# Expert weights of four and five blocks held ahead, and the last tile's router before its row transposes

## What was changed

More buffers hold expert weights ahead. The constant tables (rope, mix_c, mix_p, inv_p, win, fwd_p, feat) are laid into one tensor of two weight units, which become down buffers (the first in both layers, the second in layer 1 alone); those that layer 1 needs again are loaded anew at the end of layer 0. The projection's ring units 4 and 5 are a gate/up buffer, parts of yT are down buffers, parts of hT a gate/up buffer. Layer 0 then holds four blocks' gate/up and down before block 0, and afterwards turns over three of the four; layer 1 holds and turns over five. Two blocks' gate/up (and the first down tiles, three in layer 1, one in layer 0) are issued when the Hyena stage has ended, before the output projection. The router's scratch moves from yT to work. The last tile's router runs ahead of the transposes of its rows, its modulation ahead of the choice of experts for the tile before, and the slot weights are computed after the first block's gate/up instead of ahead of it. The filter work for layer 1 begins two blocks later (blocks 4 to 26 instead of 2 to 24). The diff, without the lines that only follow from these:

```diff
@@ -124,13 +124,14 @@
         fwd_s = sb("fwd_s", [P, 4, LS])
         inv_s = sb("inv_s", [P, 4, LS])
         mix_s = sb("mix_s", [P, 4, LS])
-        fwd_p = sb("fwd_p", [P, 1, 2 * LP])
-        inv_p = sb("inv_p", [P, 2, LP])
-        mix_p = sb("mix_p", [P, 1, 2 * LP])
-        mix_c = sb("mix_c", [P, 2, CH])
-        feat = sb("feat", [EMB, T])
-        win = sb("win", [P, NT, CH])
-        rope = sb("rope", [P, 2, LS])
+        tables = sb("tables", [P, 2 * UNIT + P])
+        rope = at(tables, 0, 2, LS)
+        mix_c = at(tables, 1024, 2, CH)
+        mix_p = at(tables, 1536, 1, 2 * LP)
+        inv_p = at(tables, 1792, 2, LP)
+        win = at(tables, UNIT, NT, CH)
+        fwd_p = at(tables, UNIT + 1280, 1, 2 * LP)
+        feat = tables[0:EMB, UNIT + 1536:UNIT + 1536 + T]
         sq = sb("sq", [P, 6, P])
         ident, ones, mean_c, tri, mask_l, mask_r = [sq[:, i, :] for i in range(6)]
         iota_ = sb("iota", [P, P + 2 * TOPK * NT + 2 * NE + 1])
@@ -228,8 +229,8 @@
         g1b = at(work, 0, 2, D)
         rtmp = at(work, 3072, 2, HALF)
         htok = at(work, 4096, 2, D)
-        g2h = at(yflat, 3072, 2, HALF)
-        geff = at(yflat, 4096, SLOTS, HALF)
+        g2h_l = [at(yflat, 3072, 2, HALF), at(yflat, 4096, 2, HALF)]
+        geff_l = [at(yflat, 4096, SLOTS, HALF), at(work, 4736, SLOTS, HALF)]
 
         xg = at(work, 0, SLOTS, HALF)
@@ -241,21 +242,22 @@
         nfb = at(hflat, 2 * UNIT, D)
         units = [ring[:, i, :] for i in range(6)] + [v.rearrange("p q t -> p (q t)") for v in (inv_s, mix_s, fwd_s)] \
             + [hflat[:, i * UNIT:(i + 1) * UNIT] for i in range(2)]
-        gu_units = [[(0, 1), (3, 4), (6, 7)], [(0, 1), (3, 4), (6, 7), (9, 10)]]
-        dn_units = [[2, 5], [2, 5, 8]]
+        units += [tables[:, i * UNIT:(i + 1) * UNIT] for i in range(2)] + [yflat[:, i * UNIT:(i + 1) * UNIT] for i in range(2)]
+        gu_units = [[(6, 7), (4, 5), (0, 1), (9, 10)], [(6, 7), (4, 5), (0, 1), (2, 3), (9, 10)]]
+        dn_units = [[11, 2, 3, 13], [8, 11, 12, 13, 14]]
 
         R = [0]
 
         def rt(*dims):
             o = R[0]
             R[0] += int(np.prod(dims))
-            return at(yflat, o, *dims)
+            return at(work, 3072 + o, *dims)
 
         lg = at(work, 7680, NT, 36)
         oh_slot = at(work, 7168, 2, TOPK, P)
         oh_entry = at(work, 7860, 2, 2, TOPK, NE)
         oh_rank = at(work, 8116, TOPK, NE)
-        kept_slot = at(work, 6144, 2 * NT, P)
+        kept_slot = at(work, 4736, 2 * NT, P)
         R[0] = 0
         route = sb("route", [P, 1000])
 
...
@@ -504,32 +506,33 @@
...
                 + 16 * l * apos[32:40].count(j % 4)
 
-        def uses(l, slots, q, n):
-            return len([i for i in range(n) if i % len(slots[l]) == q])
-
-        def gu_slot(l, n):
-            return n % len(gu_units[l])
-
-        def dn_slot(l, n):
-            return n % len(dn_units[l])
+        def slot_of(l, n):
+            return n % 5 if l else n if n < 4 else (n - 4) % 3
+
+        def slot_before(l, n):
+            return n - 5 if l else n - 4 if n < 7 else n - 3
+
+        def uses(l, q, n):
+            return len([i for i in range(n) if slot_of(l, i) == q])
 
...
@@ -721,34 +725,44 @@
                 gate = io["exp_gate"].rearrange("l e (p k) f -> (l e) p (k f)", k=KC)
                 up = io["exp_up"].rearrange("l e (p k) f -> (l e) p (k f)", k=KC)
                 down = io["exp_down"].rearrange("l e (p k) f -> (l e) p (k f)", k=2)
-                ahead_g, ahead_d = len(gu_units[l]), len(dn_units[l])
                 sp.wait_ge(hy_inv, nth(l, hy_inv, 4))
                 sp.wait_ge(a_used, 32 + 16 * l)
+                sp.wait_ge(hy_zn, nth(l, hy_zn, 4))
+                for q in range(2):
+                    sp.wait_ge(w_full[q], w_count(l, OUT_U + q))
+                gate_up_next(0)
+                down_next(0)
+                gate_up_next(1)
+                if l:
+                    down_next(1)
+                    down_next(2)
+                sp.wait_ge(wo_mm, nth(l, wo_mm, 10))
                 gate_up_next(2)
                 if l:
+                    gate_up_next(3)
+                else:
+                    down_next(1)
                     down_next(2)
-                sp.wait_ge(wo_mm, nth(l, wo_mm, 10))
-                gate_up_next(0)
-                down_next(0)
                 gates_out(l, 1)
-                gate_up_next(1)
-                down_next(1)
                 sp.wait_ge(gate_out, nth(l, gate_out, 64))
                 for h in range(2):
                     src = G_dram[l, 1:2, :, h, :].to_broadcast([BR, 2, HALF])
-                    sp.dma_start(g2h[BR * h:BR * h + BR, :, :], src).then_inc(gate_in, 16)
+                    sp.dma_start(g2h_l[l][BR * h:BR * h + BR, :, :], src).then_inc(gate_in, 16)
+                sp.wait_ge(hs_mm, nth(l, hs_mm, 10))
+                sp.wait_ge(ro_mm, nth(l, ro_mm, 5))
+                gate_up_next(3 + l)
+                for q in range(SLOTS):
+                    sp.wait_ge(xg_in[q], nth(l, xg_in[q], 16))
+                down_next(3)
                 if l:
-                    sp.wait_ge(hs_mm, nth(l, hs_mm, 10))
-                    sp.wait_ge(ro_mm, nth(l, ro_mm, 5))
-                    gate_up_next(3)
-                for n in range(NSTAT + SLOTS - ahead_d):
-                    if n + ahead_d == NSTAT and l > 0:
+                    down_next(4)
+                for n in range(4 + l, NSTAT + SLOTS):
+                    if n == NSTAT and l > 0:
                         sp.wait_ge(over_clear, l)
-                    if n + ahead_g < NSTAT + SLOTS:
-                        sp.wait_ge(g_mm, nth(l, g_mm, n + 1))
-                        gate_up_next(n + ahead_g)
-                    sp.wait_ge(y_mm, nth(l, y_mm, n + 1))
-                    down_next(n + ahead_d)
+                    sp.wait_ge(g_mm, nth(l, g_mm, slot_before(l, n) + 1))
+                    gate_up_next(n)
+                    sp.wait_ge(y_mm, nth(l, y_mm, slot_before(l, n) + 1))
+                    down_next(n)
                 sp.wait_ge(ro_tab, l + 1)
                 turns = sp.value_load(nturn[0:1, 0:1], min_val=SLOTS, max_val=(NBLK - NSTAT) // SLOTS)
                 with sp.Fori(1, turns) as j:
@@ -779,6 +793,8 @@
                     in_unit(l + 1, 1)
                     ada_piece(36)
                     ada_piece(37)
+                    for dst, name in ((rope, "rope"), (mix_c, "mix_c"), (mix_p, "mix_p"), (inv_p, "inv_p")):
+                        table(dst, name, tab_in)
                 if l + 1 < DEPTH:
                     sp.wait_ge(over_done, 4 * (l + 1))
                     sp.sem_clear(over_range)
@@ -1367,25 +1383,25 @@
                 pe.wait_ge(ro_lg, nth(l, ro_lg, NT - 1))
                 columns_of_x(l, 1, NT - 1, (4, 1))
                 ranks(NT - 2)
-                pe.wait_ge(h_act, norm_event(l, 1, NT))
-                pe.wait_ge(h_dve, norm_event(l, 1, NT))
+                router(NT - 1)
                 pe.wait_ge(hs_ev, nth(l, hs_ev, 2 * (NT - 1)))
                 rows_of_h(NT - 1)
-                router(NT - 1)
                 entries(NT - 2)
                 ranks(NT - 1)
                 entries(NT - 1)
                 pe.wait_ge(x_mid, nth(l, x_mid, 20))
                 mm(ps[:, 4, 96:96 + NE], ones, before[:, NT, :], start=True, stop=True).then_inc(ro_wm, 1)
-                pe.wait_ge(ro_w, l + 1)
-                for q in range(2):
-                    for t in range(NT - 1):
-                        mm(ps[:, 4, 0:NE], kept_slot[:, q * NT + t, :], ohw[:, q * NT + t, :],
-                           start=(q + t == 0), stop=(q * NT + t == 2 * NT - 2))
-                for q in range(2):
-                    last = mm(ps[:, 4, NE:2 * NE], kept_slot[:, q * NT + NT - 1, :], ohw[:, q * NT + NT - 1, :],
-                              start=(q == 0), stop=(q == 1))
-                last.then_inc(ro_wm, 1)
+                def slot_weights():
+
+                    pe.wait_ge(ro_w, l + 1)
+                    for q in range(2):
+                        for t in range(NT - 1):
+                            mm(ps[:, 4, 0:NE], kept_slot[:, q * NT + t, :], ohw[:, q * NT + t, :],
+                               start=(q + t == 0), stop=(q * NT + t == 2 * NT - 2))
+                    for q in range(2):
+                        last = mm(ps[:, 4, NE:2 * NE], kept_slot[:, q * NT + NT - 1, :], ohw[:, q * NT + NT - 1, :],
+                                  start=(q == 0), stop=(q == 1))
+                    last.then_inc(ro_wm, 1)
 
                 def rows_in(s):
 
...
@@ -1426,23 +1442,23 @@
                     pe.wait_ge(gu_sem(l, n), gu_count(l, n))
                     gate_up(s, n).then_inc(g_mm, 1)
                     if l + 1 < DEPTH:
-                        if n == 2:
+                        if n == 4:
                             filter_first(l + 1)
-                        elif n == 4:
+                        elif n == 6:
...
@@ -1457,6 +1473,8 @@
```

(124 more changed lines are left out.)

## The computation

```python
def hier_moe(h, rc_w, rc_b, rf_w, rf_b, e_gate, e_up, e_down):
    ...
    lc = (t @ rc_w + rc_b).astype(jnp.float32)
    pc = jax.nn.softmax(lc, axis=-1)
    grp = lax.top_k(lc, 1)[1][:, 0]            # 1 of 4 groups
    ...
    top_l, top_i = lax.top_k(lf[rows, grp], TOP_K)   # 2 of its 8 experts
    gw = jax.nn.softmax(top_l, axis=-1) * pg[:, None]
    ...
    def run(args):
        tok, e = args
        xb = t[tok]
        return (jax.nn.silu(xb @ e_gate[e]) * (xb @ e_up[e])) @ e_down[e]
    ...
```

## Where the time went without the edit

| | us |
|---|---|
| median of 3 runs | 1504.18 (1501.71 to 1509.85) |
| the profiled execution | 1504.9 |
| its span in the trace | 1503.1 |
| TensorE busy in the span | 1267.5 (84%) |
| VectorE busy | 695.3 (46%) |
| ScalarE busy | 330.4 (22%) |
| GpSimd busy | 261.8 (17%) |

### Its profile

One profiled execution on the slowest core, in us unless ns is written; L12 is line 12 of the kernel. 1 busy time (PEld: TensorE's weight loads), 2 busy tenths in 40 slices (PEclk: granted clock), 3 DMA queues, 4 the chain that ended last, 5 costly groups with the idle time before them and its releaser, 6 DMA issues.

```text
span 1503.1 us, 17386 instructions
## 1 busy us (share of the span) xinstructions
PE 1267.5 (84%) x6662; PEld 739.4 (49%) x6662; DVE 695.3 (46%) x1544; ACT 330.4 (22%) x663; POOL 261.8 (17%) x265
## 2 busy tenths in 40 slices
PE   3899998988997888999883999898799788888880
PEld 1456474455555445555441466544555554454440
DVE  3327456365353554553334077454725524343335
ACT  4411124310332111111114011442013311111112
POOL 4210110001001233232230017100000022322220
PEclk9999999999995999999996899999999789999895
DMA  9747330064017999999988430204420679999975
GB/s 351 278 175 259 140 109 28 29 208 147 15 58 246 385 370 409 382 412 392 402 340 338 194 112 21 88 28 123 172 112 28 257 292 418 418 417 418 415 307 219
DMA packets 74101, 357.49 MB, mean 238 GB/s; under 512 B 13261, under 2 KB 22091, under 8 KB 38824
## 3 DMA queue, kind: packets, MB, share of 16 engines
q1 hardware_dynamic: 58588, 323.34, 55.5%
q0 software_dynamic: 12704, 22.03, 4.0%
q10 hardware_dynamic: 2732, 11.08, 1.9%
HBM read 339.31 MB, written 31.23 MB: 247 GB/s over the span
## 4 chain that ended last, share of the span: by engine, by line
PE 64%; DMA 14%; DVE 12%; issue 4%; ACT 3%; POOL 1%; SPq 1%; ACTq 0%; POOLq 0%; DVEq 0%
PE ps L1348 9%; PE ps L1402 9%; PE ps L1417 8%; DMA work<-h_scratch,tabs 5%; PE ps L1188 5%; PE ps L1093 4%; DMA ring<-in_ada_w 3%; PE ps L1149 3%; PE ps L957 2%; PE ps L1120 2%; PE ps L1281 2%; DMA work<-h_scratch,icol 2%; PE ps L1409 2%; DMA work<-y_scratch 2%; PE ps L1010 1%
## 5 line engine op out<-in xcount | busy, mean ns | idle before, releaser
L1402 PE MATMUL ps<-ring,work 128*64 128x256 f32 x1312 | 156.9, 394 | 2.9 <-ACT work L1773 1.5
L1417 PE MATMUL ps<-ring,work 128*64 128x512 f32 x456 | 127.9, 687 | 28.5 <-DVE work L2323 18.8
L1348 PE MATMUL ps<-ring,yT 128*128 128x512 f32 x320 | 141.0, 595 | 1.0 <-DVE yT L2138 1.0
L1402 PEld LDWEIGHTS ps<-ring,work 128*64 128x64 f32 x1312 | 101.5, 144 | 74.4 <-issue 31.9
L889 POOL DMA_INDIRECT y_scratch<-work,tabs x56 | 66.2, 1183 | 313.5 <-DVE work L2329 313.5
L884 POOL DMA_INDIRECT work<-h_scratch,tabs x60 | 64.9, 1082 | 288.9 <-DVE tabs L2229 258.9
L2329 DVE TENSOR_TENSOR work<-ps,yT 128x512 f32<-128x512 f32 x56 | 38.7, 692 | 137.9 <-PE ps L1417 137.9
L2015 DVE SCALAR_TENSOR_TENSOR work<-work,prmT 128x655 f32<-128x655 f32 x120 | 97.8, 898 | 0.0
L1348 PEld LDWEIGHTS ps<-ring,yT 128*128 128x128 f32 x320 | 59.5, 190 | 70.3 <-issue 68.4
L1188 PE MATMUL ps<-hT,ring 128*128 128x512 f32 x192 | 90.9, 617 | 1.1 <-DVE ring L2032 1.1
L1780 ACT ACTIVATE work<-ps 64x256 f32<-64x256 f32 x56 | 21.1, 376 | 295.2 <-PE ps L1402 295.1
(11 more groups left out here) (395 smaller groups left out, 2099.4 us busy)
## 6 DMA issues: line engine op xcount, KB each, us to landing
ring<-in_exp_down SPq DMA_DIRECT2D x57, 1024.0 KB, 11.5
ring<-in_exp_gate SPq DMA_DIRECT2D x41, 1024.0 KB, 9.7
ring<-in_exp_up SPq DMA_DIRECT2D x41, 1024.0 KB, 12.7
ring<-in_ada_w SPq DMA_DIRECT2D x40, 1024.0 KB, 7.9
inv_s<-in_exp_gate SPq DMA_DIRECT2D x20, 1024.0 KB, 9.6
mix_s<-in_exp_up SPq DMA_DIRECT2D x20, 1024.0 KB, 12.7
ring<-in_w_in SPq DMA_DIRECT2D x16, 1024.0 KB, 8.3
fwd_s<-in_exp_down SPq DMA_DIRECT2D x11, 1024.0 KB, 16.9
```

The costliest lines, as they stand in the source:

```text
L1348: last = mm(ps[:, (4, 6)[n % 2], :], yT[:, k, t * P:(t + 1) * P], wo[k // 2][:, k % 2, h * HALF:(h + 1) * HALF], start=(k == 0), stop=(k = ...
L1402: last = mm(ps[BR * q:BR * q + BR, 1, 0:FE], xe[:, s, kb, BR * h:BR * h + BR], w[q][:, k, :], start=(k == 0), stop=(k == KC - 1))
L1417: last = mm(ps[BR * h:BR * h + BR, 3, :], he[:, s, k, :], wd[:, k, HALF * h:HALF * h + HALF], start=(k == 0), stop=(k == 1))
```

## Timing with the edit

The kernel now needs 0.85% less time.

The changed kernel takes 1492.41 us (median of 12 runs, 1487.11 to 1500.25), the kernel before 1506.05 us in the same runs: ratio 0.9915, 95% interval 0.9899 to 0.993, that is 0.85% or 12.8 us faster (the two medians lie 13.6 us apart). The profiled execution of after, 1487.11 us, is its fastest (span 1485.3); that of before stands 17.8 us higher in span, so the pair of traces shows some 5 us more than the ratio does.

A forecast was written before the change was run, and what follows sets the result against it. The prediction took expert weights at full DMA load to bind the MoE stages. It summed 1504 - 13 (7 us in layer 1, 6 in layer 0) + 2 = 1493 us, with 1482 to 1505 in 8 of 10 cases.

The forecast's parts named there:

- down weights land late toward the end of layer 1's stage: Late in the MoE stage, 1.4 us gaps ahead of the down matmuls were read as down weights landing late.
- layer 1 would gain 7 us: Layer 1's MoE stage: 4.2 MB loaded earlier, 10 us less traffic at 410 GB/s, of which 7 us was taken as gain.
- layer 0 would gain 6 us from the same cause: Layer 0's MoE stage: the same 4.2 MB and 10 us less traffic, of which 6 us was taken as gain.
- the slot weights, leaving the gather's shadow, would cost 2.5 to 4.6 us a layer, mostly covered: Inside each layer's first expert: slot weights take 4.6 us cold or some 2.5 warm, mostly covered where weights bind.
- the router ahead of its row transposes wins nothing: Last tile's router: no gain, as rank matmuls wait for a choice following the modulation and the later row store gates the gather.
- reloading the tables may cost 1 us: Between the layers: reloading 0.9 MB of tables may cost 1 us.

## Review

### Why the prediction was right in its sum and wrong in its parts

The forecast was 1493 us, 0.7% faster; measured 1492.4, 0.85% faster. The main cause is the reserve of expert weights in layer 1: with the number of buffers alone put back, layer 1's 28 static blocks took 216.6 us as before the change, with the new number 205.0, and the ratio to the kernel before went from 0.9915 to 0.9974, 8.9 us of the 12.8. Below, a head is the time from the end of a layer's output projection to its first scatter, the static blocks are the 28 experts of the fixed loop, the dynamic blocks the rest.

- **That down weights land late toward the end of layer 1's stage** was read from a gap of 1.4 us with no engine named. Right: the load issued at 1309.31 us landed 21.0 us later, and the matmuls began then. The Trainium skill's page "Perfetto Trace Analysis", section "Optimization Strategy", says that the same gap repeating on the engine that should be saturated can mean that there is too little room for the next tile, in the number of buffers or the size of tiles. The trace agrees: five blocks of buffers let a load take 26.1 us with no wait.
- **That layer 1 would gain 7 us** was too little: 11.3 us in its static blocks, and 2.1 more in its dynamic ones in the traces. The step took the 4.2 MB held ahead as 10 us of traffic and discounted that to 7. The traffic was sized about right, though only 2.0 MB of it were in before the first gathered rows and the other down tiles came in the stage's first 40 us, where the DMA had room (12.8 MB moved before, 14.8 after). The discount had the wrong sign. Nearly every late load cost TensorE its clock besides the wait: behind six of the seven gaps that the trace of before shows from 1330 to 1424 us, eight down matmuls took 3.4 to 3.6 us instead of 1.94. The granted clock of 1370 to 1410 us was 0.88 before and 1.00 after.
- **That layer 0 would gain 6 us from the same cause** is the step that failed. Its static blocks took 234.5 us with the deep reserve and 234.3 without: the reserve does nothing for them. They take 8.7 us each with the filter work among them, TensorE waits for no weights in them, and with the old number of buffers their down loads land in 13.1 us at most, with about 15 us to do so. Only the dynamic blocks of layer 0 show the reserve (64.8 us without, 62.0 with, one trace each), and its head pays for it (40.9 us without, 44.4 with). The static blocks did gain 3.9 us against the kernel before, for which the sum had no term. Moving the filter work two blocks later in the kernel before, and nothing else, gave a ratio of 0.9973, some 4 us; in its trace 2.5 us of that lie in these blocks. So the filters' place is the likely source, and where it acts isn't shown. The DMA share, 1.00 in layer 0 and 1.02 in layer 1, hid the difference; TensorE's gaps showed it.
- **That the slot weights, leaving the gather's shadow, would cost 2.5 to 4.6 us a layer, mostly covered** had the wrong culprit. The heads did lose 2.3 and 2.0 us, and it was not covered: with the old order of the head in place the kernel took 1486.9 us (0.9877). But with the slot weights left inside block 0 and only one 2 MB load held back behind the first gather, the heads fell to 39.8 and 40.4 us, below before's 42.1 and 41.8, and the kernel took 1486.6 us (0.987).
- **That the router ahead of its row transposes wins nothing, since the row store becomes late and gates the gather** was right: the store is issued 5 us later, and in layer 0 it lands after 9.0 us beside the weights load, 3.1 us without it. The Trainium skill, page "DMA: Bandwidth & Descriptors", section "Queues, rings and completion order", says that a DMA engine takes turns between queues packet by packet; a small store then shares with a load but isn't behind it. The trace agrees only in part: the store, issued at 465.1 us, landed at 474.1, 0.5 us ahead of the second of the two megabytes issued just before it, at three times its own time.
- **That reloading the tables may cost 1 us** isn't seen: from layer 0's last scatter to the end of layer 1's output projection the traces show 384.0 us, before 386.4.

So one term too small (layer 1), one too large (layer 0, where another part of the change brought some of what the reserve did not) and heads that cost 4.3 us where about 1 was allowed made up a sum that came out right. That they cancelled so closely is luck. What the filters' shift takes away stays open.

### What to carry to other kernels

A stage whose DMA share is 1.00 isn't for that reason starved: find the compute engine's gaps and check the landing time of the load behind them against the matmul's start, stage by stage, before pricing more buffers. Compare the time that a load takes to land with the time that its buffers give it: at most 13.1 us against about 15 in layer 0, 20.6 to 23.5 against 19.7 late in layer 1. More buffers can give back more than the time of the bytes held ahead, here 13.4 us in layer 1's blocks for 10 us of traffic, because they also take away the slow clock after the gaps. Loads put ahead must keep off the short transfers on the critical path: holding one 2 MB load until the first gather had landed was worth as much as undoing the whole reordering of the head.

### What the runs showed of the hardware

- A 0.5 MB store to DRAM took 2.6 to 4.0 us from issue to landing with little or nothing beside it, 5.0 to 5.9 us behind the tail of a weights load and 8.1 to 10.5 us when 2 MB or more of weights from another queue were in flight throughout; a first row gather took 2.9 against 5.9 us.
- Over stretches of 40 us in layer 1's stage the DMA engines topped out at 417 to 419 GB/s whatever the queue's depth. The Trainium skill, page "DMA: Bandwidth & Descriptors", section "Where 436 GB/s comes from", gives 435 GB/s as the ceiling of the fabric; the traces stay 4% under it with gathers and scatters among the loads. The same section says that for transfers from HBM its side, some 358 GB/s, binds; for this one core the traces show 417 to 419, and the measurement decides.
- Waits of about 1 us on late weights come in every second block (9.8 us, then 7.2), not a little in each. Block 16's load was late and its down matmuls slow; block 17's load landed at 1347.4 us and its down matmuls began at 1347.6. So, as I read it, the slow clock after one gap lets the next load catch up.
